# Unread products in TensorE's three waits between the router logits and the first expert

## The edit

A helper issues n products of 512 bf16 columns with 128x128 weights into one PSUM bank, each starting the bank anew. Both operands are views of a constant tile. It is called with 8 after the logits (bank 5), with 14 after the second half of the b2 terms (bank 1), and with 8 after the first expert's rows are transposed (bank 1, first pass only). The products stand in TensorE's queue ahead of the next wait. Nothing reads what they write.

```diff
--- before.py
+++ after.py
@@ -96,6 +96,7 @@
         bank = ctx.enter_context(nc.psum_tensor("bank", [P, 8, 512], F32))
         ident, tri_le, tri_gt = cst[:, C_ID:C_LE], cst[:, C_LE:C_GT], cst[:, C_GT:C_ONE]
         ones = cst[:, C_ONE:C_END]
+        one_b, zero_b = ident.bitcast(BF16)[:, 0:P], cst[:, 0:256].bitcast(BF16)
 
         class Region:
 
@@ -614,6 +615,11 @@
             return nc.tensor.matmul(ps, a_lo, b_hi, start=False, stop=stop)
 
 
+        def keep_busy(n, b):
+
+            for _ in range(n):
+                nc.tensor.matmul(bank[:, b], one_b, zero_b, start=True, stop=True)
+
         def step_granules(c, passes, e, last):
 
             if not last:
@@ -2064,6 +2070,7 @@
                                          start=(k == 0), stop=(k == KD - 1))
                 m.then_inc(logit_psum, 1)
 
+            keep_busy(8, 5)
             pe.wait_ge(mask_ready, 2)
             masks = mask.rearrange("p t e -> p (t e)")
             nc.tensor.matmul(bank[:, 1, 0:TT * NE], tri_lt, masks, start=True, stop=False)
@@ -2103,6 +2110,7 @@
                                              stop=(j == TT * TOPK - 1 and v == 1))
             m.then_inc(table_psum, 1)
             b2_terms(1)
+            keep_busy(14, 1)
             pe.wait_ge(pick_ready, 4)
             for j in range(TT * TOPK):
                 for v in range(2):
@@ -2167,6 +2175,8 @@
                 base = passes * STEPS
                 g = first_granules(passes)
                 rows(passes * NE)
+                if not later(passes):
+                    keep_busy(8, 1)
                 pe.wait_ge(one3_set, 1)
                 pe.wait_ge(xt_lo, passes * NE + 1)
                 hidden(g[0], g[1], 0, base, passes * NE)
```

## The program it belongs to

```python
def moe_ffn(h, router_w, router_b, w1, b1, w2, b2):
    ...
    logits = (tok @ router_w + router_b).astype(jnp.float32)
    top_val, top_idx = lax.top_k(logits, TOP_K)
    weights = jax.nn.softmax(top_val, axis=-1)
    ...
    def expert_block(args):
        xb, e = args
        hid = xb @ w1[e] + b1[e]
        return clamped_swiglu(hid) @ w2[e] + b2[e]
```

## Baseline

| | before |
|---|---|
| median of three runs | 2135.6 us |
| the profiled execution | 2133.42 us, span 2131.5 us |
| TensorE (PE) busy | 2047.4 us, 96% of the span |
| VectorE (DVE) busy | 1572.9 us, 74% |
| ScalarE (ACT) busy | 1265.3 us, 59% |
| share of the chain that ended last | PE 87%, DVE 6%, ACT 2%, DMA 2%, issue 2% |
| mean granted clock of TensorE | 0.977 of full |

### One profiled run, no edit

The page is one execution under the profiler, slowest core; times in us unless marked ns, Lnnn a source line. Parts: engine busy times, 40 slices in busy tenths (PEclk is TensorE's granted clock), DMA queues, the critical chain, the costliest instruction groups (busy, mean ns, idle before and its releaser), DMA issues.

```text
span 2131.5 us, 27230 instructions
## 1 busy us (share of the span) xinstructions
PE 2047.4 (96%) x9549; PEld 1635.8 (77%) x9549; DVE 1572.9 (74%) x1514; ACT 1265.3 (59%) x1320; POOL 325.1 (15%) x210
## 2 busy tenths in 40 slices
PE   6999999999999999979999999999999999999993
PEld 5888887777777788857787878787878787878782
DVE  4233335466766644379999999999999999999986
ACT  4344343355555542327777777777777777777772
POOL 0000000030321300011121212111212121212141
PEclk9999999899999999979999999999999999999996
DMA  6542222212220382449999999999999999999994
GB/s 227 173 151 79 88 84 94 100 60 80 78 80 15 122 297 79 163 150 336 368 367 366 364 364 365 372 358 372 365 359 365 367 373 366 373 365 371 363 390 151
DMA packets 241099, 530.87 MB, mean 249 GB/s; under 512 B 16687, under 2 KB 28271, under 8 KB 240976
## 3 DMA queue, kind: packets, MB, share of 16 engines
q1 hardware_dynamic: 227184, 498.19, 65.1%
q0 software_dynamic: 12944, 29.38, 3.7%
q10 hardware_dynamic: 912, 2.49, 0.3%
HBM read 508.61 MB, written 38.70 MB: 257 GB/s over the span
## 4 chain that ended last, share of the span: by engine, by line
PE 87%; DVE 6%; ACT 2%; DMA 2%; issue 2%; SPq 0%; POOL 0%; POOLq 0%; DVEq 0%; ACTq 0%
PE bank L612 25%; PE bank L614 25%; PE bank L613 24%; DVE arena L1075 1%; PE bank L1375 1%; PE bank L2122 1%; PE bank L2148 1%; PE bank L2141 1%; PE bank L1513 1%; PE bank L1486 1%; DVE wlo L599 1%; ACT whi L594 1%; DMA t_plain<-in_w_dram 1%; PE bank L1361 1%; DVE arena L1998 1%
## 5 line engine op out<-in xcount | busy, mean ns | idle before, releaser
L599 DVE TENSOR_TENSOR wlo<-raw,whi 128x2048 fp32r<-128x2048 f32 x316 | 722.8, 2300 | 193.4 <-ACT whi L594 184.8
L594 ACT ACTIVATE whi<-raw 128x2048 fp32r<-128x2048 f32 x316 | 602.8, 1912 | 74.0 <-PE bank L614 58.4
L612 PE MATMUL bank<-whi,t_hi 128*128 128x512 f32 x1312 | 523.5, 399 | 4.8 <-issue 2.4
L614 PE MATMUL bank<-whi,t_lo 128*128 128x512 f32 x1312 | 513.0, 391 | 0.0
L613 PE MATMUL bank<-wlo,t_hi 128*128 128x512 f32 x1312 | 512.9, 391 | 0.0
L599 DVE TENSOR_TENSOR wlo<-t_plain,whi 128x2048 fp32r<-128x2048 f32 x128 | 292.9, 2289 | 57.4 <-ACT whi L594 57.3
L612 PEld LDWEIGHTS bank<-whi,t_hi 128*128 128x128 f32 x1312 | 254.8, 194 | 65.7 <-issue 16.1
L594 ACT ACTIVATE whi<-t_plain 128x2048 fp32r<-128x2048 f32 x128 | 245.6, 1920 | 97.4 <-PE bank L614 93.0
L614 PEld LDWEIGHTS bank<-whi,t_lo 128*128 128x128 f32 x1312 | 254.6, 194 | 49.6
L613 PEld LDWEIGHTS bank<-wlo,t_hi 128*128 128x128 f32 x1312 | 255.1, 194 | 47.4 <-issue 1.0
L612 PE MATMUL bank<-t_hi,whi 128*128 128x512 f32 x608 | 246.2, 405 | 2.4 <-DVE t_lo L980 1.9
(11 more groups left out here) (303 smaller groups left out, 2290.9 us busy)
## 6 DMA issues: line engine op xcount, KB each, us to landing
raw<-in_w_dram SPq DMA_DIRECT2D x256, 1024.0 KB, 6.6
t_plain<-in_w_dram SPq DMA_DIRECT2D x128, 1024.0 KB, 7.0
raw<-in_w_in_dram SPq DMA_DIRECT2D x42, 1024.0 KB, 5.2
y_d<-cst SPq DMA_DIRECT2D x4, 2048.0 KB, 11.8
raw<-in_w_branch_ssm_dram SPq DMA_DIRECT2D x8, 1024.0 KB, 12.1
raw<-in_w_in_dram SPq DMA_DIRECT2D x8, 512.0 KB, 5.3
yt_d<-arena SPq DMA_DIRECT2D x16, 256.0 KB, 2.2
arena<-yt_d SPq DMA_DIRECT2D x4, 1024.0 KB, 9.7
```

What stands on the lines that cost most here:

```text
L594: nc.scalar.activation(whi[:, g.slot], landing[g.raw], ACT.Copy).then_inc(hi_done, 1)
L599: nc.vector.tensor_tensor(wlo[:, g.slot], landing[g.raw], whi[:, g.slot].bitcast(F32), ALU.subtract).then_inc(lo_done, 1)
L612: nc.tensor.matmul(ps, a_hi, b_hi, start=start, stop=False)
L614: return nc.tensor.matmul(ps, a_lo, b_hi, start=False, stop=stop)
```

## Measured

About level: a run takes 0.38% less time than it did.

The kernel takes 2128.01 us with the change (median of 8 runs, 2126.33 to 2130.12) and 2135.89 us without it (8 runs, 2134.22 to 2139.58). The ratio is 0.9962, 95% interval 0.9951 to 0.9972: 8 us less by the ratio, 6.0 to 10.5 by the interval.

A forecast was written before the change was run, and what follows sets the result against it. The prediction saw a VectorE–TensorE relay between router logits and first expert, TensorE idle in three places; gains of 1.5, 0.8 and 1.9 us made 4.2, taken as 3.8, giving 2131.8 us, range 2128.0 to 2135.5.

The forecast's parts named there:

- only a raised clock can pay for the products: Bursts of 8, 14 and 8 unread products in TensorE's three idle places remove no real work; only a higher clock gains.
- a clock that never rises: Strongest opposing case: clock stays low or falls in every gap, overhangs of 0.4, 1.9, 1.0 us unpaid; 2138.9 us; slower 0.04.
- The first burst, taken at 1.5 us net: Before the rank products: costs 0.4 us, shortens rank, count and b2 products, table 1 to 3 us sooner; 1.5 net.
- The second burst, taken at 0.8 us: Before the later-table product: costs about 1 us, product 2.74 to about 1.4 us, row transposes lose about 0.5; 0.8 net.
- The third burst, taken at 1.9 us: Fits the 2.42 us wait before the first expert; its first nine or ten products step by 0.23, not 0.43 us.
- the later 7.27 us wait: Wait at 962.67 ending on VectorE, whose chain starts at the first expert product's end; moves earlier, doesn't swallow the gain.
- cut by 0.4 for bursts that miss their rise: The three terms, together 4.2 us, were taken as 3.8 for phases in which a burst misses its rise.

## Review

### Why the direction was right and the size half of what was measured

The main cause of the measured 7.9 us (2135.89 to 2128.01 us) is TensorE's clock: the unread products bring it from the low level (granted 0.50, 1.2 GHz) to the high one (2.4 GHz) for 15 of the 25 us between the start of the first burst and the first expert, and for the whole start of that expert. The number that shows it: with the same products in the same places on 32 of 128 rows, TensorE was busy for 28.7 of 32.0 us, the clock stayed at 0.50 from the first burst into the first expert, and the kernel took 2136.84 us against 2135.53 us before, a ratio of 1.0.

The Trainium skill, "TensorE: Matmul & The Clock Gate", in "What's actually happening", says "the default state is throttled, and activity releases the throttle." The traces agree for the bursts on 128 rows, and they show that not every full queue releases it. The router logits (32-column f32 products) ran without a gap while the clock fell from 1.00 to 0.50 at 899.3 us in the trace of before.

**That only a raised clock can pay for the products** was right, as the run on 32 rows shows. Forecast for a clock that never rises was 2138.9 us; measured 2136.84 us. There the second burst, charged 1.9 us for outlasting its wait, outlasted nothing.

**The first burst, taken at 1.5 us net, was mis-sized; this is the step that failed most.** The forecast saw that the products behind it would get shorter and the table come 1 to 3 us sooner, and took the low half of that, because the small f32 products behind the burst may let the clock fall again. In the changed kernel's trace it held from 909.4 to 916.2 us, and the first table came 3.3 us sooner, counted from the start of VectorE's mask reduction; in two more traces with this burst it came 2.8 us sooner. The burst's own cost, charged at 0.4 us, is in these figures; it made the rank products start 0.2 us later. What the forecast did not size is that TensorE itself was the late engine there: VectorE waited 3.48 us for a table product that stood in TensorE's queue behind 3.76 us of b2 products. At the high level TensorE got from the rank products to the table product in 6.0 instead of 10.5 us, and 3.3 of these 4.5 us reached the table before VectorE became the late engine. With the first burst left out the kernel took 2132.57 us, 4.6 us more than with all three. In the traces this is 3.3 us of the table and 1.2 us by which the second burst then outlasts its wait.

**The second burst, taken at 0.8 us, was mis-sized too.** It was charged 1 us for outlasting its wait, as if the three bursts didn't touch each other. With the first burst in place the b2 products ahead of it end sooner, so that it starts 13.6 us after the mask instead of 17.5 us (the trace without the first burst), and it leaves 0.88 us of idle time: it outlasts nothing. The later-table product (1.53 instead of 2.74 us) and the row transposes behind it get 1.8 us shorter together, as forecast, but the first expert comes only 1.3 us sooner by it: the pause between the transposes and the first expert grew from 2.42 to 2.95 us, as VectorE, still at the tables, begins its part of splitting the rows 0.6 us after ScalarE's part is done (930.00 against 929.43 us), where before it began at once. With this burst left out the kernel took 2130.14 us, 2.1 us more.

**The third burst, taken at 1.9 us, is 1.6 us between these two traces, but more in the typical execution.** Nine products of the first expert stepped by 0.43 instead of 0.23 us in the profile before, and the forecast took these nine for typical. That profile was of a lucky execution, 2.5 us under its median. In two other traces with no third burst 13 and 14 of them ran low, and the first 25 products took 2.7 and 2.8 us longer than with it. Without this burst alone the kernel took 2131.32 us, 3.3 us more by the medians (5.1 us by the two ratios, each against its own runs of the kernel before).

**That the later 7.27 us wait would not swallow the gain** was right: it is 7.25 us after the change and ends 6.5 us sooner, and the end of the kernel comes 5.2 us sooner between the two traces.

**The whole**: 3.8 us was forecast, 7.9 measured, at the very edge of the range (2128.0); faster by over 0.2% had a chance of 0.40. Between the two traces the three terms are 3.3, 1.3 and 1.6 us, 6.2 together, against 1.5, 0.8 and 1.9 in the forecast. Between the ends of the two traces only 5.2 us of this are left, as the stretch behind the later wait took 1168.8 us before and 1170.0 to 1170.8 us in six of the seven other traces, the changed kernel's among them. The rest up to 7.9 is that the profile before lay 2.5 us under its median, which is about what it was faster there (1.3 us) and in the first expert (1.1 us). The terms as written added up to 4.2 us and were then cut by 0.4 for bursts that miss their rise. Such a miss exists: in the trace with the first burst alone the clock stayed low from there until late in the first expert's first 25 products. The single-omission losses (4.6, 2.1 and 3.3 us) add up to 10.0 us, more than the 7.9 of all. That is what bursts that help one another would give, as the first makes room for the second; but each of these differences is uncertain by about 3 us, so the times do not show it. How often one burst misses was not counted.

### What to carry to other kernels

Where a wait of a few microseconds leaves TensorE at its low clock ahead of a chain of small products, unread products on all 128 rows can pay, if they end before the wait does. Read first whether TensorE's own queue is the late one behind the wait: there every low-clock product on the path costs its half, until the other engine becomes the late one. Judge such a burst by the median of many runs, and don't size it from one trace, as the rise comes early, late or not at all from execution to execution.

### What the runs showed of the hardware that was not expected

- A busy TensorE is not enough for the high clock. Products of 512 columns on 32 rows kept it busy for 28.7 of 32.0 us at a granted clock of 0.50; on 128 rows the same count raised it. That it is the rows was tried only for these products.
- The rise does not follow the burst at a fixed distance. Behind the first burst, with the same program up to there, the clock rose 0.3 us after the burst's end in one trace (909.4 against 909.1 us), 1.8 us after it in another (912.1 against 910.3 us), and not at all in a third. The Trainium skill, "TensorE: Matmul & The Clock Gate", in "What's actually happening", says that the number of low-clock products before the rise varies from run to run of one kernel. The traces fit this, though each is of another kernel: without the third burst 13 and 14 products at the start of the first expert ran low in two traces, and nine in that of before.
- The clock can fall within a wait of 2.95 us: in the kernel without the third burst it was at 1.00 while the first expert's rows were transposed (to 930.2 us), fell at 932.3 us, and was at 0.50 for the first product at 933.17.
- Products on 32 rows ran beside other 32-row products on other rows: with the bursts on rows 0 to 31 and the b2 products on rows 64 to 127, the second burst of 14 and the eight b2 products were through in 6.2 us together, where 3.78 and 6.0 us one behind the other were expected.
